# Attention steps: values of unit n-3 ahead of the turning of unit n-2

## The edit

The two calls in TensorE's loop over the steps change places, and so do the two copies in ScalarE's loop. VectorE, GpSimd and the transfers are as they were.

```diff
 # TensorE
                 if n in PIECE_STEP:
                     piece(PIECE_STEP.index(n))
+                if n >= 3:
+                    values(n - 3)
                 if 2 <= n <= NU + 1:
                     probs_turned(n - 2)
-                if n >= 3:
-                    values(n - 3)
 # ScalarE
                 if n in PIECE_STEP[1::3]:
                     first_gate(PIECE_STEP[1::3].index(n))
+                if n >= 3:
+                    outputs(n - 3)
                 if 2 <= n <= NU + 1:
                     turned(n - 2)
-                if n >= 3:
-                    outputs(n - 3)
```

## The program it belongs to

```python
def sink_attention(q, k, v, valid, sinks):
    s = jnp.einsum('...qkgd,...skd->...kgqs', q, k, preferred_element_type=jnp.float32) * (SWA_HD ** -0.5)
    s = jnp.where(valid, s, -jnp.inf)
    ...
    p = jax.nn.softmax(jnp.concatenate([s, sink], axis=-1), axis=-1)[..., :-1]
    return jnp.einsum('...kgqs,...skd->...qkgd', p.astype(v.dtype), v)

def mem_attention(q, mk, mv):
    ...
    s = jnp.einsum('bthd,bshd->bhts', q, mk.astype(q.dtype), preferred_element_type=jnp.float32) * (XA_HD ** -0.5)
    p = jax.nn.softmax(s, axis=-1)
    o = jnp.einsum('bhts,bshd->bthd', p.astype(q.dtype), mv.astype(q.dtype))
    return o.reshape(B, T, XA_Q)

# the layer
o_g, conv_new, s_new = gdn_branch(qkv, a, b, z, conv0, s0, ...)
o_s = swa_prompt(q_s, k_s, v_s, attn_sinks[l])
o_x = mem_attention(q_x, mk, mv)
x = merge_and_channel_mix(x, (o_g, o_s, o_x), gate_pre, w_branch[l], w_o[l], ...)
```

## The kernel as it stood

| what | before |
|---|---|
| median of 3 runs | 1150.1 us (1149.03 to 1152.12) |
| profiled execution: time, span | 1148.96 us, 1147.2 us |
| granted TensorE clock, mean | 0.998 |
| TensorE matmul busy (PE) | 1121.8 us, 98% |
| VectorE (DVE) busy | 673.5 us, 59% |
| ScalarE (ACT) busy | 468.4 us, 41% |
| GpSimd (POOL) busy | 168.7 us, 15% |

### Profiler output for the unedited kernel

One profiled execution on the slowest core, in us unless ns is written; L12 is line 12 of the kernel. 1 busy time (PEld: TensorE's weight loads), 2 busy tenths in 40 slices (PEclk: granted clock), 3 DMA queues, 4 the chain that ended last, 5 costly groups with the idle time before them and its releaser, 6 DMA issues.

```text
span 1147.2 us, 17827 instructions
## 1 busy us (share of the span) xinstructions
PE 1121.8 (98%) x7121; PEld 1000.7 (87%) x7121; DVE 673.5 (59%) x1048; ACT 468.4 (41%) x887; POOL 168.7 (15%) x115
## 2 busy tenths in 40 slices
PE   9999998999999999999999999999999999999997
PEld 8999986676668888899999988998899899889975
DVE  3765437432276555577887646347694288348657
ACT  4443455213555454643433332332364146315520
POOL 3233214031442122231111002000000000000000
PEclk9999999999999999999999999999999999999999
DMA  6223233007253332241222440123212221322132
GB/s 232 74 74 110 85 101 26 19 1 216 68 194 135 111 110 69 90 147 56 93 74 93 164 148 1 56 73 110 68 63 92 92 83 65 111 73 75 56 129 92
DMA packets 55252, 106.90 MB, mean 93 GB/s; under 512 B 11102, under 2 KB 32134, under 8 KB 54022
## 3 DMA queue, kind: packets, MB, share of 16 engines
q1 hardware_dynamic: 55174, 105.81, 28.0%
HBM read 99.32 MB, written 7.40 MB: 93 GB/s over the span
## 4 chain that ended last, share of the span: by engine, by line
PE 80%; DVE 3%; ACT 1%; issue 1%; DMA 0%; DVEq 0%
PE psum L1307 24%; PE psum L811 15%; PE psum L1426 13%; PE psum L1274 6%; PE psum L1291 4%; PE psum L949 3%; PE psum L928 3%; PE psum L907 2%; PE psum L1155 1%; PE psum L931 1%; PE psum L1134 1%; PE psum L1118 1%; PE psum L1173 1%; PE psum L955 1%; PE psum L1180 1%
## 5 line engine op out<-in xcount | busy, mean ns | idle before, releaser
L1307 PE MATMUL psum<-w_high,hid_low 128*128 128x512 f32 x280 | 109.0, 389 | 0.0
L1307 PE MATMUL psum<-w_high,hid_high 128*128 128x512 f32 x280 | 109.0, 389 | 0.0
L1307 PE MATMUL psum<-w_low,hid_high 128*128 128x512 f32 x280 | 108.9, 389 | 0.0
L1726 DVE TENSOR_TENSOR w_low<-raw,w_high 128x1024 fp32r<-128x1024 f32 (+2 forms) x44 | 56.5, 1285 | 80.6 <-ACT w_high L2419 80.2
L2419 ACT CAST w_high<-raw 128x1024 fp32r<-128x1024 f32 (+2 forms) x44 | 47.0, 1069 | 128.7 <-PE psum L1307 105.0
L811 PE MATMUL psum<-xa_high,wa_high 128*128 128x320 f32 x320 | 74.1, 313 | 1.8 <-DVE xa_low L1502 1.8
L811 PE MATMUL psum<-xa_high,wa_low 128*128 128x320 f32 x320 | 72.9, 309 | 0.0
L811 PE MATMUL psum<-xa_low,wa_high 128*128 128x320 f32 x320 | 72.8, 309 | 0.0
L1307 PEld LDWEIGHTS psum<-w_high,hid_low 128*128 128x128 f32 x280 | 52.5, 188 | 10.9
L1307 PEld LDWEIGHTS psum<-w_low,hid_high 128*128 128x128 f32 x280 | 52.6, 188 | 10.9
L1307 PEld LDWEIGHTS psum<-w_high,hid_high 128*128 128x128 f32 x280 | 52.6, 188 | 10.7
(11 more groups left out here) (444 smaller groups left out, 3028.3 us busy)
## 6 DMA issues: line engine op xcount, KB each, us to landing
raw<-w_tiles SPq DMA_DIRECT2D x60, 512.0 KB, 3.5
ring<-w_h SPq DMA_DIRECT2D x18, 512.0 KB, 3.6
ring<-w_piece SPq DMA_DIRECT2D x24, 256.0 KB, 2.7
gate_raw<-w_mix SPq DMA_DIRECT2D x12, 512.0 KB, 4.5
pair_raw<-w_tiles SPq DMA_DIRECT2D x12, 512.0 KB, 4.5
work<-cmkT SPq DMA_DIRECT2D x8, 512.0 KB, 4.4
work<-cmv SPq DMA_DIRECT2D x8, 512.0 KB, 5.5
raw<-w_mix SPq DMA_DIRECT2D x13, 256.0 KB, 2.9
```

Of the source, the lines that this page charges most:

```text
L1307: mm = pe.matmul(column_quads(ps[bank][:, :]), act[part][:, k, tok(t)], column_quads(weights[weight])[:, :, kk * P:(kk + 1) * P], start=st ...
L1726: dve.tensor_tensor(w_low[slot][:, 0:width], raw[slot][:, 0:width], w_high[slot][:, 0:width], ALU.subtract).then_inc(sem("low_out"), 1)
```

## On the chip

The kernel needs nearly the same time, 0.23% more.

| what | before | after |
|---|---|---|
| median | 1150.2 us (20 runs, 1147.65 to 1154.1) | 1153.15 us (20 runs, 1150.32 to 1155.19) |
| ratio to before | 1 | 1.0023, 95% interval 1.0015 to 1.0031 |
| profiled execution: time, span | 1148.96 us, 1147.2 us | 1154.92 us, 1153.1 us |
| steps 5 to 34, from the piece of step 5 to the first product behind attention | 135.22 us | 137.90 us |

By the ratio the kernel became 2.65 us slower (1.7 to 3.6 us). The steps of attention from step 5 on became 2.68 us slower in the profiled executions, which accounts for it.

The account below looks back on a forecast made before the run. The prediction took TensorE to set the pace where the change acts, so that only its waits count. Waits of 0.9 + 0.3 + 0.4 = 1.6 us gave 1151.7 us, between 1149.5 and 1153.8 us.

Parts of the forecast that it names:

- the change removes and adds no instruction: TensorE in attention, where its waits came to 0.9 us: the change can only open or close waits of TensorE.
- a piece covers the copy: Steps with a piece (24 products): it covers everything of the copy of the turned probabilities, so no wait there.
- the scores of memory units cover it: Four steps without a piece: these scores last longer than the copy of the turned probabilities, so nothing is added.
- Steps 13, 19 and 26: Scores alone cover the copy: done at 1.22 us, TensorE ready at 1.07 us; 0.3 us waiting with semaphore, 0.9 us together.
- step 32: End of attention, no scores: already waits for a copy, now the output's copy stands ahead too; about 0.3 us more.
- the last one, 34: End of attention: last values wait out a whole copy, before only the output's copy of 0.28 us; about 0.4 us more.
- The risk named for a slower end: All ten steps without a piece wait some 0.5 us each, ScalarE coming late with its two copies: 1155 us.

## Afterwards

### Why the prediction was right in its range and short in its sum

The kernel became 2.65 us slower by the ratio; 1.6 us slower was forecast, and the range, 1149.5 to 1153.8 us, held the measured 1153.15 us. In each step TensorE turns (transposes) the probabilities of one unit and multiplies the turned probabilities of the unit before with its values; most steps also have scores and a "piece" of 24 other products. Two causes of about equal size make up the loss, 1.40 us of changes of form on TensorE and 1.28 us in steps that wait, and the forecast had only the second. That the range held is in part luck: it reached 2.1 us above the forecast, and the waits had been put 0.3 us too high, which made up for some of the missing 1.40 us.

**The half that was missed: changes of form on TensorE, 1.40 us.** By form is meant how much of TensorE's array a matmul uses. The forecast said that the change removes and adds no instruction, so that it can only open or close waits. That step failed. In a step with a window unit's values and a piece, such as step 21, TensorE waits for nothing before or after, and yet the step takes 5.90 us in place of 5.74 us. The same four transposes take 0.59 us behind half-array values where they took 0.44 us behind a piece. Before, the order was piece, turning (both whole array), values (half array), scores (partial): three changes of form per step, with that into the next piece. Afterwards the values stand between two whole-array groups and there are four. Where the values use the whole array in any case (prompt memory units), the same swap cost 0.00 and 0.01 us. With the window values put on the whole array in both orders, the swap's cost in six such steps went from 0.14-0.16 us to at most 0.01 us, also when those values were made shorter than the original ones; in steps whose values had kept the partial form it stayed at 0.14 to 0.15 us. What these runs don't separate is the form from the order of products: in all of them partial values take turns between two or more outputs, and whole-array values finish one output first. The Trainium skill says in "TensorEngine Tiling (Array Packing)", Key Properties, that changing the tiling mode drains TensorE. The trace agrees in that one change more costs time, about 0.15 us; that TensorE drains at it is not shown here. In the steps with the whole-array scores of memory units the number of changes stays the same, and the swap gave back 0.04 to 0.11 us per interval. The sum is taken from the step lengths: 1.33 + 0.01 - 0.34 + 0.10 us, and 0.30 us for two steps with a sample unit's values that lie in intervals with a wait (estimated at the 0.15 us of the others; the timeline has the same 0.09 us behind the piece and 0.06 us in the turning there).

**The half that was seen: steps that wait for the copy, 1.28 us for 1.6 us forecast.** The values read a copy of the turned probabilities that ScalarE makes, 0.59 us long, and in the new order only the scores and a piece cover it. That a piece covers the copy held: no step with a piece waits. That the scores of memory units cover it held for the total, as the intervals with them became shorter; but with whole-array values the weight loads there waited for the copy, at 0.07 us each time. Steps 13, 19 and 26, with window scores alone, were put at 0.9 us and cost 0.40 us (0.16, and 0.12 twice, with 0.12 us in each between the scores and the values): in step 13 the scores start 0.53 us behind the turning's start, not 0.44 us, and the values 0.06 us behind the copy's end, not the 0.15 us that the forecast had left for a semaphore. The step that has neither scores nor piece, 32, was put at 0.3 us and cost 0.50 us; the last one, 34, at 0.4 us and cost 0.38 us.

**A reason that was wrong.** For step 32 the forecast blamed the output's copy, now ahead of the copy of the turned probabilities on ScalarE. In the trace the latter begins as soon as the turning ends, at 488.22 us; the output's copy was done 0.25 us earlier. The values wait because nothing stands between the turning and them: the whole copy of 0.59 us runs in the open. ScalarE's new order is not a cost beside TensorE's new order but what keeps it bearable: with TensorE's order changed alone the kernel was 4.5 us slower (ratio 1.0039, 1.0018 to 1.0061; in the traces from step 5 on 4.63 us, against 2.68 us with both changed), since the next values then waited for an output bank that ScalarE emptied too late. With ScalarE's order changed alone it was 2.6 us slower (1.0023, 1.0010 to 1.0036), 2.35 us of it in the five steps that wait and nothing in the steps with a window unit's values and a piece.

**The risk named for a slower end**, that all ten steps without a piece wait 0.5 us, did not come about: five of them wait for the copy, and cost 0.12 to 0.50 us.

What stays open: why the swap gave back 0.04 to 0.11 us where partial values meet the whole-array scores of memory units. No run took that apart.

### What to carry to other kernels

On a TensorE that waits for nothing, the order of its groups still had a price, 0.15 us a step here: count how often whole-array and partial matmuls change places in a step, and keep groups of one form together. A list of waits did not show this loss; the length of a step from one fixed point to the next does. When two engines work through the same pair of stages, their orders belong together: here either order alone cost about as much as both (2.6 us), or more (4.5 us).

### What the runs showed of the hardware

- One more change between whole-array and partial matmuls per step cost 0.14 to 0.16 us: 0.09 us of it shows between the piece and the values (3.72 us from the start of the one to that of the other, where whole-array groups follow a piece after 3.63 us) and 0.06 us in the turning, which takes 0.59 us up to the scores behind half-array values and 0.53 us behind whole-array ones.
- Half-array matmuls ran at least partly side by side. Eight of them (128\*64 weights, 128 columns streamed) took 0.59 us, the eight whole-array ones in their place 0.89 us, in the chain of waits. The Trainium skill ("TensorEngine Tiling (Array Packing)", Key Properties) says that different tiles can load and multiply in parallel, and this trace agrees.
